# Merge's first tiles: the order of loads, halves and the wait for the output weights

### What is the reference?

```python
y_a = o_a.reshape(B, S, MIX_WIDTH) @ w_branch[0]
y_b = o_b.reshape(B, S, MIX_WIDTH) @ w_branch[1]
gates = jax.nn.sigmoid(g_br.reshape(B, S, N_BRANCH, D_MODEL))
x = x + ((gates[:, :, 0] * y_a + gates[:, :, 1] * y_b) @ w_out).astype(x.dtype)
h2 = rms_norm(x, norm_ffn_gain).reshape(B * S, D_MODEL)
x = x + hier_moe(h2, ...)
```

### What does the change do?

Loads: the first gates come after the eight branch weights (before: after four of them), the second rows directly behind them, ahead of the output weights; the first x and the small tensors come after the output weights. On ScalarE and VectorE the first tile's sigmoid and mix and the second rows' halves come after the eight branch pieces, and the first mix's halves after (ScalarE: before) the fifth output piece; before, all but the sigmoid came after the sixteenth. TensorE waits for the output weights' halves at the first output product instead of ahead of the second tile's branch products.

```diff
@@ def sync(sp) @@
-            if j == 3:
+            if j == KD - 1:
                 load_tile(sp, 0, "gates")
-            if j == KD - 1:
-                load_tile(sp, 0, "x")
-                sp.dma_start(gain[:], io["norm_ffn_gain"].partition_broadcast(P)).then_inc(small_in, 16)
-                sp.dma_start(b_route[:], io["b_router"].partition_broadcast(P)).then_inc(small_in, 16)
-                sp.dma_start(w_route[:], io["w_router"].rearrange("(k p) n -> p k n", p=P)).then_inc(small_in, 16)
-        sp.wait_ge(o_turned, 1)
-        load_tile(sp, 1, "o")
+                sp.wait_ge(o_turned, 1)
+                load_tile(sp, 1, "o")
+        load_tile(sp, 0, "x")
+        sp.dma_start(gain[:], io["norm_ffn_gain"].partition_broadcast(P)).then_inc(small_in, 16)
+        sp.dma_start(b_route[:], io["b_router"].partition_broadcast(P)).then_inc(small_in, 16)
+        sp.dma_start(w_route[:], io["w_router"].rearrange("(k p) n -> p k n", p=P)).then_inc(small_in, 16)
         feed(sp, 0, output=False)
@@ def step_pe(pe, t, ..., second=False) @@
         if output and branches:
+            if second:
+                pe.wait_ge(w_split, PIECES)
             pe.wait_ge(m_low, t)
             output_half(pe, 0)
@@ def tensor(pe) @@
-        pe.wait_ge(w_split, PIECES)
-        step_pe(pe, 1, routes=False)
+        step_pe(pe, 1, routes=False, second=True)
@@ def scalar(act) @@
-            if j == 6:
+            if j == KD:
                 act.wait_ge(gates_in, 16)
                 act.activation(gates[:], gates[:], ACT.Sigmoid).then_inc(opened, 1)
+                act.wait_ge(o_turned, 2)
+                act.activation(o_hi[:], turn[:], ACT.Copy).then_inc(o_high, 1)
+            if j == KD + KD // 2:
+                act.wait_ge(m_turned, 1)
+                act.activation(m_hi[:], turn[:], ACT.Copy).then_inc(m_high, 1)
             act.wait_ge(w_loaded[j], 16)
...
-        step_act(act, 0, output=False, routes=False)
+        act.wait_ge(gates_in, 32)
+        act.activation(gates[:], gates[:], ACT.Sigmoid).then_inc(opened, 1)
         step_act(act, 1, routes=False)
@@ def vector(dve) @@
+            if j == KD:
+                mix(dve, 0)
+                dve.wait_ge(o_high, 2)
+                dve.tensor_tensor(o_lo[:], turn[:], o_hi[:].bitcast(F32), ALU.subtract).then_inc(o_low, 1)
             dve.wait_ge(w_high, j + 1)
             dve.tensor_tensor(w_lo[j // KD][:, j % KD], w_raw[j // KD][:, j % KD],
                               w_hi[j // KD][:, j % KD].bitcast(F32), ALU.subtract).then_inc(w_split, 1)
+            if j == KD + KD // 2:
+                dve.wait_ge(m_high, 1)
+                dve.tensor_tensor(m_lo[:], turn[:], m_hi[:].bitcast(F32), ALU.subtract).then_inc(m_low, 1)
         dve.wait_ge(small_in, 48)
-        step_dve(dve, 0, output=False, routes=False)
         step_dve(dve, 1, routes=False)
```

More of the change, by code:

```diff
@@ L1309, in count, with step_pe @@
         pe.matmul(out[:, EXPERTS:], s.ones_b[:], both[:], start=True, stop=True).then_inc(counted, 1)
-    def step_pe(pe, t, branches=True, o_next=True, output=True, routes=True, first=False):
+    def step_pe(pe, t, branches=True, o_next=True, output=True, routes=True, first=False, second=False):
         if branches:
@@ L1493, in read_logits, with mix @@
         dve.tensor_tensor(logits[:], out, b_route[:], ALU.add).then_inc(logits_read, 1)
+    def mix(dve, t):
+        chain = Chain(dve, m_chain, t * 2)
+        dve.wait_ge(a_done, t + 1)
+        dve.wait_ge(opened, t + 1)
+        chain.mark(dve.tensor_tensor(m[:], y[:, 0], gates[:, 0:D], ALU.mult))
+        dve.wait_ge(b_done, t + 1)
+        chain.link(dve.tensor_tensor(m_b[:], y[:, 1], gates[:, D:], ALU.mult))
+        dve.tensor_tensor(m[:], m[:], m_b[:], ALU.add).then_inc(m_done, 1)
     def step_dve(dve, t, branches=True, o_next=True, output=True, routes=True):
         if branches:
[L1497 to L1503, removed]
+            mix(dve, t)
         if routes:
```

### What does the profiler show before the change?

How to read it: one execution, slowest core, us unless ns; L and a number is a source line. 1 busy time by engine, 2 the same in 40 slices (tenths; PEclk the granted TensorE clock), 3 DMA queues, 4 the chain that set the end, 5 groups by cost and what they waited for, 6 DMA issues and landing times.

```text
span 1719.2 us, 23126 instructions
## 1 busy us (share of the span) xinstructions
PE 1597.7 (93%) x8247; PEld 1304.3 (76%) x8247; DVE 1042.1 (61%) x1247; ACT 766.0 (45%) x812; POOL 565.2 (33%) x452
## 2 busy tenths in 40 slices
PE   7999999999999999995899995699999999999993
PEld 6888787778877778884688884478878787777772
DVE  5211355565655425444455555788888888888885
ACT  4310332332332332214222213477777777777773
POOL 2311354342553404320001011243344344344334
PEclk9999999999999999997899997799999999999997
DMA  6221432332230404327333333699999999999986
GB/s 220 99 92 68 127 117 77 117 96 68 62 117 31 138 35 153 117 97 274 130 110 110 129 148 151 232 366 361 362 371 369 362 375 366 370 372 373 367 297 233
DMA packets 111808, 346.39 MB, mean 201 GB/s; under 512 B 15996, under 2 KB 44844, under 8 KB 86016
## 3 DMA queue, kind: packets, MB, share of 16 engines
q1 hardware_dynamic: 101312, 327.08, 51.6%
q0 software_dynamic: 10432, 18.45, 4.1%
HBM read 301.90 MB, written 65.34 MB: 214 GB/s over the span
## 4 chain that ended last, share of the span: by engine, by line
PE 25%; DMA 13%; POOL 4%; DVE 4%; issue 4%; ACT 2%; SPq 1%; POOLq 0%; ACTq 0%
DMA x_nat<-h_mid,gather_at 6%; DMA we_raw<-in_w_experts 5%; PE banks_ffn L1777 2%; PE banks_ffn L1779 2%; PE banks_ffn L1778 2%; DVE we_lo L1939 2%; PE banks_ffn L1285 2%; PE banks_ffn L1287 2%; PE banks_ffn L1286 2%; POOL x_mid L2024 2%; PE banks_ffn L1272 2%; PE banks_ffn L1273 2%; PE banks_ffn L1274 2%; PE banks_ffn L1279 1%; PE banks_ffn L1795 1%
## 5 line engine op out<-in xcount | busy, mean ns | idle before, releaser
L1939 DVE TENSOR_TENSOR we_lo<-we_raw,we_hi 128x2048 fp32r<-128x2048 f32 x192 | 432.7, 2288 | 56.5 <-ACT we_hi L1842 53.3
L1842 ACT ACTIVATE we_hi<-we_raw 128x2048 fp32r<-128x2048 f32 x186 | 352.9, 1916 | 88.9 <-PE banks_ffn L1779 72.8
L956 PE MATMUL p_bank<-w_hi,ht_hi 128*128 128x512 f32 x720 | 305.5, 424 | 2.4 <-DVE ht_lo L723 1.6
L958 PE MATMUL p_bank<-w_hi,ht_lo 128*128 128x512 f32 x720 | 284.5, 395 | 0.0
L957 PE MATMUL p_bank<-w_lo,ht_hi 128*128 128x512 f32 x720 | 283.5, 394 | 0.0
L1777 PE MATMUL banks_ffn<-we_hi,x_hi 128*128 128x512 f32 x512 | 207.3, 405 | 2.9 <-DVE x_lo L1943 2.9
L924 POOL TENSOR_TENSOR beta<-beta,prod 128x512 f32<-128x512 f32 (+3 forms) x120 | 131.7, 1110 | 217.5 <-DVE prod L776 217.5
L1779 PE MATMUL banks_ffn<-we_hi,x_lo 128*128 128x512 f32 x512 | 201.6, 394 | 0.0
L1778 PE MATMUL banks_ffn<-we_lo,x_hi 128*128 128x512 f32 x512 | 200.8, 392 | 0.0
L776 DVE TENSOR_TENSOR_SCAN prod<-keep,prod 128x512 f32<-128x512 f32 (+3 forms) x120 | 128.8, 1103 | 83.8 <-ACT keep L631 78.7
L719 DVE COPY stage<-p_bank 128x512 f32<-128x512 f32 x90 | 61.9, 688 | 172.1 <-PE p_bank L958 171.8
(11 more groups left out here) (325 smaller groups left out, 2743.2 us busy)
## 6 DMA issues: line engine op xcount, KB each, us to landing
we_raw<-in_w_experts SPq DMA_DIRECT2D x192, 1024.0 KB, 11.0
projected<-stage SPq DMA_DIRECT2D x90, 256.0 KB, 2.0
w_raw<-in_w_main SPq DMA_DIRECT2D x80, 256.0 KB, 4.8
gates<-projected SPq DMA_DIRECT2D x9, 1024.0 KB, 4.9
qkvr<-projected SPq DMA_DIRECT2D x9, 768.0 KB, 5.6
o_nat<-mixed SPq DMA_DIRECT2D x9, 512.0 KB, 3.3
x_mid<-x_new SPq DMA_DIRECT2D x9, 512.0 KB, 2.9
h_mid<-h_new SPq DMA_DIRECT2D x9, 512.0 KB, 2.6
```

Of the source, the lines that this page charges most:

```text
L956: pe.matmul(out, ht_hi[:, k, rows], w_hi[:, j], start=(k == 0), stop=False)
L958: last = pe.matmul(out, ht_lo[:, k, rows], w_hi[:, j], start=False, stop=(k == KD - 1))
L1842: act.activation(w_hi[:, j], w_raw[:, j], ACT.Copy).then_inc(high[j], 1)
L1939: dve.tensor_tensor(w_lo[:, j], w_raw[:, j], w_hi[:, j].bitcast(F32), ALU.subtract).then_inc(split[j], 1)
```

### How long did it take before?

| what | value |
|---|---|
| median of 3 runs | 1719.93 us (1717.57 to 1723.35) |
| the profiled execution: time, span | 1721.89 us, 1719.2 us |
| TensorE matmul (PE) busy | 1597.7 us (93%) |
| VectorE (DVE) busy | 1042.1 us (61%) |
| ScalarE (ACT) busy | 766.0 us (45%) |

### What happened to the run time?

The edit saved 0.91% of the run time.

The changed kernel takes 1705.07 us (median of 4 runs, 1704.28 to 1707.29) against 1720.55 us for the kernel before (4 runs): the ratio is 0.9909, 95% interval 0.9895 to 0.9923. The forecast was 1707 us with a range of 1702 to 1712. The profiled execution took 1704.49 us, its span is 1702.8 us (1719.2 before); TensorE is busy for 1594.1 us, 94% of it.

What follows compares the result with a forecast made beforehand. The prediction took TensorE at the merge's start to be held up by loads and VectorE's order of work. Second products starting near 815 instead of 828.06 gain 13 us: 1719.93 - 13 = 1707 us, range 1702 to 1712.

Steps and rivals of the forecast that it cites:

- the late load of the second tile's rows: Start of the merge: second rows load behind all eight output weights and the small tensors; 8.5 us of TensorE's wait.
- the mix behind the eight splits of the output weights: VectorE at the merge's start: the mix stands behind eight output splits, 10.17 us, and would no longer wait for them.
- the earlier turn of the second rows: TensorE, merge start: the turn follows the first products at once, 10.4 us sooner than 820.58.
- a way from there to the second tile's branch products: From the second rows' turn to the second products: some 5 us instead of 7.5, the mix starting once gates are open.
- the 1.9 us gap: Middle of the first branch products: the 1.9 us wait goes as gates no longer split the stream; end near 810.2.
- Just in time: VectorE ends mix, two halves' splits and eight output splits about 824.5, before the second products end about 826.5.
- The sigmoid, expected at 805 to 808: First tile's gates: the sigmoid and its table load would move to about 805 to 808.
- The other outcome that the prediction allowed for: First output product: late gates and splits make TensorE wait 13 us or more, ending at 1726 us; slower given 0.02.
- All of it at the end: After the merge's start: TensorE runs without gaps through all tiles, so the 13 us gain reaches the end whole.

Runs made afterwards that it cites:

- a second comparison: The changed kernel run again, unaltered, beside 11 runs of the kernel before (1720.76 us) on one chip: 1706.07 us, ratio 0.9915.

### Why was the prediction right?

**What bounds the start of the merge.** The prediction named the late load of the second tile's rows and the mix behind the eight splits of the output weights (the making of their low halves) on VectorE, together. The runs show both, and a third that it gave no price, TensorE's early wait for the output weights' halves: with the loads moved alone the kernel took 1720.38 us, with the order on ScalarE and VectorE (and TensorE's wait) moved but not the loads 1721.17 us, against 1721.37 us before on the same chip, neither to be told from no change. With loads and order moved but TensorE still waiting for all output halves ahead of the second products it took 1718.45 us. Of the kernels that ran, only the one with all three takes 1705 to 1706 us. The main cause of the outcome is that the second tile's branch products, which need no output weight, no longer run behind the output weights in any queue: not behind their loads, not behind their eight splits on VectorE (10.2 us), not behind TensorE's wait for them. They start 27.0 us after the stage's first load instead of 40.7. Each of the three holds these products up by itself: with the rows loaded late they start at 39.0 us, with VectorE in the old order at 38.8, with TensorE's wait in its old place at 34.9. With the rows loaded early and nothing else, TensorE's wait of 8.5 us for the load became one of 15.3 us for VectorE. Loads and wait moved without the order did not run; with the loads alone moved the output halves were done before the mix began, so the wait was not what ended last there.

**The sum.** The gain was added up from two steps. It gave 10.4 us for the earlier turn of the second rows (measured 11.0: 33.25 less 22.26 us from the stage's first load) and a way from there to the second tile's branch products of 5 instead of 7.5 us (measured 4.8). So 13 us were forecast and 13.7 came. The first products were to end without the 1.9 us gap; they did, 2.3 us sooner (24.74 to 22.43). The gap was the first gates: put back into the middle of the branch weights' loads, they moved the second tile's products by 2.2 us in one execution and 5.6 in another.

**What the sum lacked.** The clock. Before, TensorE did nothing from 812.07 to 820.58, and its granted clock fell; after, its longest gap there is 2.92 us, and the clock stays. The rows of both kernels (stretch, length, busy time and count of PE, PEld, DVE, ACT, POOL; granted clock; DMA share; GB/s), before:

```profile
816.00:820.00 4.00, 0.00 (x0) 0.00 (x0) 3.85 (x4) 3.34 (x4) 0.00 (x0) 0.50 0.69 275
820.00:824.00 4.00, 1.97 (x8) 1.57 (x8) 3.91 (x5) 1.43 (x2) 0.00 (x0) 0.50 0.00 0
824.00:828.00 4.00, 1.53 (x8) 1.56 (x9) 2.32 (x2) 0.00 (x0) 0.00 (x0) 0.50 0.40 115
828.00:832.00 4.00, 4.00 (x17) 3.33 (x17) 0.00 (x0) 1.90 (x2) 0.00 (x0) 0.85 0.68 281
```

After:

```profile
808.00:812.00 4.00, 1.07 (x10) 0.87 (x9) 3.97 (x4) 3.34 (x4) 0.00 (x0) 1.00 1.03 410
812.00:816.00 4.00, 4.00 (x22) 3.37 (x21) 4.00 (x5) 4.00 (x5) 0.00 (x0) 1.00 1.12 373
```

At 0.50 (1.2 GHz) the turn of m took 1.94 us, at 1.00 (2.4 GHz) it takes 1.06; from the second tile's first product to the first output product it took 11.5 us and takes 11.0. The 13.7 become 14.2 us. The Trainium skill (TensorE: Matmul & The Clock Gate, "Part 1: The HAM clock gate") says that the array runs at half rate after idle time and at full rate after sustained work. The 0.50 after the long gap and the 1.00 in work agree.

The clock is also in the 5 us. The reason given for them was that the mix no longer waits for the output splits. With the order moved but the rows still late, and so at the lower clock, the way from the turn of the second rows to the second tile's products took 6.0 us (819.43 to 825.46). Of the 2.7 us that this way lost, some 1.4 are thus what the reason gives, and the other 1.3 came with the higher clock, which the prediction had no term for. That this step came out at 4.8 was in part luck.

**Just in time.** VectorE was forecast to end the output weights' halves 37.2 us after the stage's first load (824.5 less 787.33), just ahead of the first output product; it ended them at 36.3, and the product started at 38.1 us. TensorE does not wait there. The sigmoid, expected at 805 to 808, ran 17.7 us after the first load (803.01), before at 17.5 (804.86): the gates land later, but ScalarE waits only 0.16 us for them, where before it came to them behind the sixth piece, which the gates' own load had held up. The other outcome that the prediction allowed for, a wait of 13 us or more at the first output product, did not come.

**All of it at the end.** The gain was to reach the end whole. From the first output product to the end of the span it is 879.6 us before and 879.4 after. TensorE is the chain through the other tiles, and the experts' loads follow from the last branch product.

**What stays open.** The medians differ by 15.5 us (14.7 in a second comparison), the stage gives 14.2. In the two profiles of the changed kernel the merge also began at 785.3 and 786.0 us, in the six others at 786.5 to 787.6, behind mixers that the change doesn't touch. The traces speak for scatter. Set against the kernel before by the same copies on VectorE, the first profile of the changed kernel had 1.97 us of its lead by 150 us (148.16 against 150.13), the second none at 468 us (468.71 against 468.68) and 1.36 at 549 us (547.89 against 549.25). An execution with the gates put back had 1.59 us there too (547.66) and had lost it at 658 us (658.48 against 658.45). So such leads come and go hundreds of us ahead of the merge; two profiles don't prove that the changed kernel's are of that kind. With TensorE's wait put back alone, 12 to 13 us were lost by the medians and 11.1 from the stage's first load to the experts' first half in the trace. The medians with the gates put back lie 4.2 and 5.1 us above the changed kernel's, where the two traces show 2.2 and 5.6 us at the second tile's products; how often the larger loss comes is not known.

### What carries over to other kernels?

Where a new stage begins, list for the first work that could run what it needs, and look for everything else that stands ahead of it in each queue: loads, each engine's program, a wait for more than is needed. Here the loads moved alone, or the order and the wait moved without the loads, changed nothing that could be measured, and loads and order without the wait gave 0.1%, where all three gave 0.9%; so an edit without effect does not clear its part. Read a long wait by what stands behind the engine that it names: the 8.5 us for a load became 15.3 us for VectorE when the load alone was moved.

### What did the runs show of the hardware that was not expected?

A short idle time of TensorE can cost more than itself, and not in each execution. With the first gates put back among the branch weights, the clock fell one us into the work behind 2.44 us of idle time (products 0.39 us long became 0.63; an idle time of 0.72 us had ended 3 us before it); in another execution of that kernel it stayed after 2.22 us at the same place. With TensorE's wait put back, it fell after 2.93 us between the turn of the second rows and the first turn of m (which took 1.80 us instead of 1.06, at a granted clock of 0.50 over 812 to 816 us); in the changed kernel it stayed at 1.00 after 2.92 us at the same place. After 2.33 us ahead of the last tile's output products it fell to 0.62 over 1034 to 1038 us in the kernel with the wait put back, and stayed at 1.00 in the kernel before after the same 2.33 us. The six times with the gates put back spread over 7 us (1708.14 to 1715.16), the changed kernel's beside them over 5; that the clock makes this difference is not shown, since only one of the six was traced.
